# Down projection in 512-column matmuls for the long sequence and 128- and 64-column ones for the short sequences

### What does this kernel compute?

```python
D_MODEL, D_FF, SEQ, DEC_BATCH, DEC_SEQ, DEPTH = 1024, 4096, 512, 8, 8, 2
...
hdn = jnp.square(jax.nn.relu(x @ w_up))
x = layer_norm(DEEPNORM_ALPHA * x + hdn @ w_down, ln2_g, ln2_b)
```

### Which lines change?

In three of the four groups of each layer the down projection calls `wide_product` instead of `product`. The 512 long-sequence tokens are one matmul into one bank, and the 64 short-sequence tokens go to the other bank of the pair: against the high weights, the high and low parts of the hidden features side by side (128 columns), and against the low weights the high part (64 columns). `b_hi` and `b_lo` become two halves of one buffer. VectorE adds the long bank and the two 64-column parts of the short bank in three instructions. The fourth group stays as it was.

```diff
-    b_hi = place("b_hi", [P, KT, N], F32R)
-    a_blo = here()
-    b_lo = place("b_lo", [P, KT, N], F32R)
+    b_both = place("b_both", [P, 2, KT, N], F32R)
+    a_blo = a_bhi + 4 * KT * N
+    b_hi, b_lo = b_both[:, 0], b_both[:, 1]
...
+        def wide_product(l, t, half_t, i, wait_k):
+
+            pe.wait_ge(split_done, l * TILES + t + 1 + RING)
+            pe.wait_ge(pair_free[i % 2], l * (TILES // 2) + half_t + 1)
+            long, short = gp[:, 2 * (i % 2), 0:SEQ], gp[:, 2 * (i % 2) + 1, 0:2 * NS]
+            for k in range(KT):
+                wait_k(k)
+                hi, lo = (w[:, i % 4, k * P:(k + 1) * P] for w in (w_hi, w_lo))
+                mm(long, hi, b_hi[:, k, NS:N], start=(k == 0), stop=False)
+                mm(long, hi, b_lo[:, k, NS:N], start=False, stop=False)
+                if k < KT - 1:
+                    mm(short.rearrange("p (a b) -> p a b", a=2), hi, b_both[:, :, k, 0:NS], start=(k == 0), stop=False)
+                mm(long, lo, b_hi[:, k, NS:N], start=False, stop=(k == KT - 1))
+                last = mm(short[:, 0:NS], lo, b_hi[:, k, 0:NS], start=False, stop=False, skip_group_check=True)
+                if k == KT - 1:
+                    last = mm(short.rearrange("p (a b) -> p a b", a=2), hi, b_both[:, :, k, 0:NS], start=False, stop=True)
+            last.then_inc(tile_done, 1)
...
                 for i in range(8):
+                    if not last:
+                        wide_product(l, g * 16 + T_FF + 8 + i, g * 8 + (T_FF + 8 + i) // 2, i,
+                                     (lambda k: pe.wait_ge(hid_ready, l * 32 + g * 8 + k + 1 + 2)) if i == 0
+                                     else (lambda k: None))
+                        continue
...
                     tile_is_done(dve, l, g * 16 + T_FF + 8 + m)
+                    if not last:
+                        glink(vec_.tensor_tensor(r[:, m, 0:NS], r[:, m, 0:NS], gp[:, 2 * (m % 2) + 1, 0:NS], ALU.add))
+                        vec_.tensor_tensor(r[:, m, NS:N], r[:, m, NS:N], gp[:, 2 * (m % 2), 0:SEQ], ALU.add)
+                        vec_.tensor_tensor(r[:, m, 0:NS], r[:, m, 0:NS], gp[:, 2 * (m % 2) + 1, NS:2 * NS],
+                                           ALU.add).then_inc(pair_free[m % 2], 1)
+                        continue
```

More of the change, by code:

```diff
@@ L1614, in _ @@
             with dve.Fori(0, 3) as g:
-                per = group(g, g * 16 + base, False)
-                assert per == 16
+                per = group(g, g * 24 + base, False)
+                assert per == 24
             n_last = group(3, base + 3 * per, True)
```

### Where does the old version spend its time?

How to read it: one execution, slowest core, us unless ns; L and a number is a source line. 1 busy time by engine, 2 the same in 40 slices (tenths; PEclk the granted TensorE clock), 3 DMA queues, 4 the chain that set the end, 5 groups by cost and what they waited for, 6 DMA issues and landing times. The chain is left out here.

```text
span 2281.5 us, 40767 instructions
## 1 busy us (share of the span) xinstructions
PE 2183.4 (96%) x16468; PEld 2135.0 (94%) x16468; DVE 918.6 (40%) x1250; ACT 333.2 (15%) x524; POOL 1461.8 (64%) x1652
## 2 busy tenths in 40 slices
PE   6999999999996999999899999999999979999995
PEld 6998999999996999999889989999999969999995
DVE  5236300542368332314661462006423872324247
ACT  1121100041003100000141210010410131000003
POOL 7544567645686766767775446765557866767673
PEclk9999999999998999999989999999999979999998
DMA  5314424234221222222313153332242212222221
GB/s 180 102 56 146 127 81 127 83 103 167 90 78 47 84 90 78 81 84 76 92 47 95 57 165 111 107 115 83 93 158 92 93 37 93 80 88 91 75 75 42
DMA packets 197500, 215.07 MB, mean 94 GB/s; under 512 B 4976, under 2 KB 188272, under 8 KB 197232
## 3 DMA queue, kind: packets, MB, share of 16 engines
q1 hardware_dynamic: 167680, 170.14, 23.8%
q10 hardware_dynamic: 29680, 42.90, 5.5%
HBM read 199.06 MB, written 13.97 MB: 93 GB/s over the span
## 5 line engine op out<-in xcount | busy, mean ns | idle before, releaser
L363 POOL TENSOR_TENSOR w_lo<-stage,w_hi 128x256 fp32r<-128x256 f32 x1280 | 1060.6, 858 | 28.0
L360 POOL TENSOR_SCALAR w_hi<-stage 128x1024 fp32r<-128x1024 f32 (+1 forms) x336 | 348.8, 1038 | 738.8 <-PE gp L410 499.7
L410 PE MATMUL gp<-x_hi,w_hi 128*128 128x288 f32 x2304 | 495.4, 297 | 1.6 <-ACTq L1008 1.0
L410 PE MATMUL gp<-x_lo,w_hi 128*128 128x288 f32 x2304 | 492.0, 295 | 0.0
L410 PE MATMUL gp<-x_hi,w_lo 128*128 128x288 f32 x2304 | 491.7, 295 | 0.0
L410 PEld LDWEIGHTS gp<-x_hi,w_hi 128*128 128x128 f32 x2304 | 370.3, 189 | 5.3 <-issue 2.6
L410 PEld LDWEIGHTS gp<-x_lo,w_hi 128*128 128x128 f32 x2304 | 370.2, 189 | 0.0
L410 PEld LDWEIGHTS gp<-x_hi,w_lo 128*128 128x128 f32 x2304 | 370.2, 189 | 0.0
L410 PE MATMUL gp<-b_hi,w_hi 128*128 128x288 f32 x1536 | 330.8, 297 | 0.0
L410 PE MATMUL gp<-b_hi,w_lo 128*128 128x288 f32 x1536 | 327.5, 295 | 0.0
L410 PE MATMUL gp<-b_lo,w_hi 128*128 128x288 f32 x1536 | 327.4, 295 | 0.0
(11 more groups left out here) (210 smaller groups left out, 2688.5 us busy)
## 6 DMA issues: line engine op xcount, KB each, us to landing
stage<-in_w_in SPq DMA_DIRECT2D x64, 1024.0 KB, 5.8
stage<-in_w_up SPq DMA_DIRECT2D x32, 1024.0 KB, 5.4
stage<-in_w_down SPq DMA_DIRECT2D x32, 1024.0 KB, 5.1
stage<-in_w_ret_out SPq DMA_DIRECT2D x8, 1024.0 KB, 5.1
stage<-in_w_mem_kv SPq DMA_DIRECT2D x8, 1024.0 KB, 5.1
stage<-in_w_out SPq DMA_DIRECT2D x8, 1024.0 KB, 5.1
s_in_c<-in_ret_state ACTq DMA_DIRECT2D x8, 512.0 KB, 4.5
out_ret_sample<-s_in_c ACTq DMA_DIRECT2D x8, 512.0 KB, 3.5
```

The lines of the kernel that those rows point to most:

```text
L360: nc.gpsimd.tensor_scalar(hi, raw, 1.0, 1.0, ALU.mult, ALU.mult).then_inc(hi_done, 1)
L363: ins = nc.gpsimd.tensor_tensor(lo[:, k:k + 2, :], raw[:, k:k + 2, :], hi[:, k:k + 2, :].bitcast(F32), ALU.subtract)
L410: last = mm(gp[:, 2 * (i % 2) + half, 0:HALF], w[:, i % 4, k * P:(k + 1) * P], x(k, half), start=(n == 0), stop=(n == 3 * nk - 1))
```

### What were the times without the change?

| | before |
|---|---|
| median of 3 runs | 2291.71 us (2281.84 to 2295.99) |
| profiled execution: own time / span | 2283.3 / 2281.5 us |
| TensorE matmul busy | 2183.4 us, 96% |
| TensorE weight load busy | 2135.0 us, 94% |
| GpSimd busy | 1461.8 us, 64% |
| VectorE busy | 918.6 us, 40% |
| ScalarE busy | 333.2 us, 15% |
| mean granted clock of TensorE | 0.98 |

### Did it help?

Slower: a run takes 2.0% more time than it did.

The changed kernel takes 2336.89 us (median of 4 runs, 2335.96 to 2338.66) against 2292.47 us before (4 runs, 2281.84 to 2295.99). The ratio is 1.020, with a 95% interval of 1.017 to 1.023: 44 us slower. Its profiled execution took 2337.53 us, with a span of 2335.7 us at a mean granted clock of 0.98.

A forecast was written before the change was run, and what follows sets the result against it. TensorE was taken to bound the down projection: 901 ns per k against 780 ns, 121 ns more over 384 k, adds 46 us to the time before. Forecast 2337 us, range 2315 to 2380; slower by over 1%: 0.84.

The forecast's parts named there:

- TensorE's pitch decides in these tiles, and nothing else: Changed down projection: TensorE's matmuls follow without a gap, about 6.24 us per tile; VectorE and GpSimd wait for it.
- Columns and the number of matmuls would bring a small gain, 11 ns per k: Down projection, by columns alone: five matmuls take 769 ns per k against 780 ns for six, 11 ns less.
- A short matmul costs the load behind it, 116 ns, whatever its columns: 128- and 64-column matmuls can't hide the next 128-column weight load, so each costs 116 ns; 121 ns more per k.
- VectorE's three adds and GpSimd lie off the path: Per down-projection tile, three adds cost perhaps 0.4 us more, off the path; GpSimd's 4.5 us fits as well.
- The levels of the sum, 780 ns per k before and 901 ns after: TensorE per k: six 288-column matmuls at 130 ns before; three long at 223 ns plus two short at 116 ns after.
- The pitch of 130 ns: Time per 288-column matmul in the down projection before the change, from twelve taking 1.56 us.
- That fp32r loads would hide behind a short matmul: Rival, down projection: only columns and count matter, 384 x 11 ns less, about 2287 us; within 1% had 0.14.
- That short matmuls run at a quarter of the rate of columns: Slow-side rival, down projection: narrow matmuls also at a quarter rate (223 and 117 ns), about 2380 us; no separate chance.

### Why was the prediction right?

The measured cause: behind each short matmul TensorE waits for the weight load of the long matmul that follows. A matmul hides only the one load after it, and a load of 128 columns takes about 110 ns, more than 128 or 64 moving columns last. With the three long matmuls cut to 32 weight columns and every moving column kept, the kernel took 2291.2 us instead of 2336.9 us, which is the time before the change (ratio 1.0005). The same cut in the short matmuls' own weights left it at 2334.7 us. The total came out closer than its terms: the forecast had each long matmul 8 ns too short, each short one 4 ns too long and each of the six matmuls of before 3 ns too short, and most of that cancelled in the difference.

- **TensorE's pitch decides in these tiles, and nothing else.** Right. A tile went from 6.40 to 7.33 us, 48 tiles make 45 us, and the kernel lost 44 us.
- **Columns and the number of matmuls would bring a small gain, 11 ns per k.** Right in sign and about in size. With the loads after the short matmuls made narrow, a tile took 6.37 us against 6.40 us before, 4 ns less per k. That tile still held one wait for a full load, where the last 128-column matmul stands behind the 64-column one: the next start came 140 ns after it, against 60 ns in mid-tile. Without these 80 ns it would be 14 ns less per k, an estimate from these starts. Columns and count alone are worth little here, since the change keeps 1728 columns per k.
- **A short matmul costs the load behind it, 116 ns, whatever its columns.** Right, and this step carried the result; the price was 112 ns by the starts in the changed kernel, for 128 columns and for 64, and 113 ns by leaving out the 64-column matmul (2293.5 us). The forecast carried it over from plain f32 matmuls with 64 moving columns, and fp32r behaved alike. Its 116 ns were a mean over eight of them that took in a short first distance (56 ns) and a last one of 0.2 us, before a load that waits for a semaphore; those between started 112 ns apart. Plain f32 also takes its columns more slowly: right behind, matmuls of 128 moving columns with only 64 weight columns to load started 109 ns apart. By that rate 64 columns are worth 55 ns, an estimate, so the 112 ns were the load there too. Widened to 256 columns, the short matmuls added only 6 us (2342.7 us), so at 64 and 128 columns their length had not set the price. With loads of 64 weight columns after the short ones the kernel took 2298.5 us, between the 2291.2 us of 32 and the 2336.9 us of 128. The Trainium skill's page "TensorE: Matmul & The Clock Gate", section "LDWEIGHTS (loading the stationary operand)", gives a load as its weight columns divided by 1.2, in ns. For 128 columns that is an estimate of 107 ns, and the distance of 0.11 us between the closest full loads in the changed kernel's trace agrees.
- **VectorE's three adds and GpSimd lie off the path.** Right. They lasted 1.1 us per tile together, where one add had lasted 0.75 us, and VectorE still waited 6.25 us per tile for TensorE. Three adds in place of one in the kernel before (of 64, 224 and 288 columns) gave 2293.0 us, ratio 1.000, and a tile stayed at 6.40 us. GpSimd was busy for 25.9 of 50 us in the changed tiles, 3.8 us of each tile's 7.33 us, where 4.5 had been forecast, and TensorE never waited for its weights there.
- **The levels of the sum, 780 ns per k before and 901 ns after.** Both a little low. In the first layer a k took 6.40 / 8 = 0.80 us before and 7.33 / 8 = 0.92 us after. The pitch of 130 ns came from a late stretch in which this one execution ran slightly faster than elsewhere; a 288-column matmul took 133 ns in most of it, and a 512-column one 231 ns, not 223 ns. By these starts a k is 6 x 133 = 798 ns before and 3 x 231 + 2 x 112 = 917 ns after. The difference was hardly touched, 117 ns per k by the tiles where 121 ns had been forecast and 45 us against 46 us, but it is luck that the errors of the two levels ran the same way.
- **The ways to another result.** That fp32r loads would hide behind a short matmul (forecast at 2287 us) fell with the measured 2336.9 us and the 112 ns for each short matmul. That short matmuls run at a quarter of the rate of columns (forecast at 2380 us) is ruled out too: 128 and 64 columns kept to 60 and 30 ns as soon as the load behind them had 32 weight columns.

### What carries over to other kernels?

Count a matmul as the longer of its moving columns and the weight load of the *next* matmul. Here, with 128 weight columns in fp32r, 64 and 128 moving columns cost 112 ns alike, the time of a load, while 256 cost 117 to 124 ns and 288 cost 133 ns, hardly more than their columns; no width between 128 and 256 was tried. Splitting 576 columns evenly into 288 + 288 keeps every matmul above the load, while 512 + 64 falls under it, and putting two short operands side by side (128 columns) doesn't reach it either. To find such a wait, look at the starts and not at the length of the short rows: it stands in the row of the matmul behind, which was 471 or 439 ns long instead of 393 ns.

### What did the runs show of the hardware?

In the one profiled execution of the kernel before, the same 288-column matmuls had a pitch of 133 ns in one stretch and 130 ns in a later one. The windows say it by their counts of matmuls (for each engine its busy us, and instructions in brackets; PE stands first), at the same granted clock of 1.00, the upper of TensorE's two levels (2.4 GHz):

```profile
980.00:1025.00 45.00, 45.00 (x339) 45.00 (x338) 5.28 (x7) 0.00 (x0) 27.03 (x35) 1.00 0.30 93
...
2110.00:2140.00 30.00, 30.00 (x233) 30.00 (x232) 3.77 (x5) 0.00 (x0) 18.22 (x24) 1.00 0.24 77
```

339 in 45 us is one per 132.7 ns, 233 in 30 us one per 128.8 ns (the counts take in the matmuls that the edges cut). By the starts the pitch is 133.3 ns in the first stretch and 130.0 ns in the second. The lower pitch begins at about 1866 us, where the granted clock has just come back from 0.50 to 1.00, and ends at about 2227 us with the granted clock still at 1.00. Over these 361 us it saves 9 us, which is also how far this execution (2283.3 us) lies below the median of 2292.5 us. No such stretch stands in the trace of the changed kernel or in those of the six experiments, where these matmuls keep to 133 ns. A pitch read from a single stretch of a single execution can thus be 2 to 3% off at an unchanged granted clock, and the runs of the kernel before spread from 2280.8 to 2296.5 us. What makes the difference wasn't tried and stays open.
